# Shorter routing, earlier slots in layer 0, and gate and up products on the two column halves of the array

**Profile.** How to read it: one execution, slowest core, us unless ns; L and a number is a source line. 1 busy time by engine, 2 the same in 40 slices (tenths; PEclk the granted TensorE clock), 3 DMA queues, 4 the chain that set the end, 5 groups by cost and what they waited for, 6 DMA issues and landing times.

```text
span 1412.3 us, 21454 instructions
## 1 busy us (share of the span) xinstructions
PE 1381.2 (98%) x8934; PEld 862.8 (61%) x8934; DVE 425.7 (30%) x1187; ACT 219.0 (16%) x501; POOL 39.7 (3%) x70
## 2 busy tenths in 40 slices
PE   6999999999999999999999999999999999999997
PEld 4557789755555555555545677986555555555553
DVE  2577724511111111111147772242111111111112
ACT  2224330221000000000022333012110000000001
POOL 0000000000000000000000000000000000000000
PEclk9999999999999999999999999999999999999999
DMA  9946884999999999999997467537999999999995
GB/s 371 385 176 238 317 344 178 394 406 405 423 427 426 428 429 428 427 429 429 425 397 276 178 262 276 238 119 316 405 411 427 426 428 428 428 429 427 429 428 221
DMA packets 62591, 509.80 MB, mean 361 GB/s; under 512 B 7872, under 2 KB 10688, under 8 KB 31808
## 3 DMA queue, kind: packets, MB, share of 16 engines
q1 hardware_dynamic: 60224, 507.82, 87.4%
q10 hardware_dynamic: 2304, 1.10, 0.3%
HBM read 507.81 MB, written 1.05 MB: 360 GB/s over the span
## 4 chain that ended last, share of the span: by engine, by line
PE 85%; DMA 7%; DVE 4%; issue 2%; ACT 1%; SPq 0%; ACTq 0%; DVEq 0%
PE bank L1664 31%; PE bank L1685 15%; PE bank L1455 8%; PE bank L1697 8%; PE bank L1528 5%; PE bank L1563 4%; PE bank L1544 4%; DMA extra<-in_w_up_dram 3%; DMA ring<-in_w_up_dram 3%; PE bank L1653 2%; DMA ring<-in_w_in_dram 2%; PE bank L1673 1%; PE bank L1511 1%; PE bank L1493 1%; PE bank L1675 1%
## 5 line engine op out<-in xcount | busy, mean ns | idle before, releaser
L1664 PE MATMUL bank<-ring,hT 128*64 128x256 f32 x3296 | 389.3, 390 | 0.8 <-DMA ring<-in_w_up_dram 0.8
L1664 PEld LDWEIGHTS bank<-ring,hT 128*64 128x64 f32 x3296 | 236.1, 134 | 132.8 <-issue 9.9
L1287 DVE SCALAR_TENSOR_TENSOR work<-work,bank 128x256 f32<-128x256 f32 x64 | 27.0, 421 | 479.6 <-ACT work L902 479.6
L1685 PE MATMUL bank<-ring,work 128*64 128x512 f32 x688 | 157.1, 598 | 0.7 <-ACT work L906 0.7
L1697 PE MATMUL bank<-work,hT 64*128 64x256 f32 x1024 | 127.8, 389 | 2.0 <-DVE hT L1295 2.0
L1455 PE MATMUL bank<-ring,hT 128*128 128x512 f32 (+1 forms) x320 | 126.9, 556 | 0.5 <-DMA ring<-in_w_in_dram 0.5
L1295 DVE COPY hT<-bank 128x512 f32<-128x512 f32 x64 | 44.3, 692 | 257.8 <-PE bank L1685 257.8
L1697 PEld LDWEIGHTS bank<-work,hT 64*128 64x128 f32 x1024 | 93.6, 186 | 37.1 <-issue 24.3
L1528 PE MATMUL bank<-hT,ring 128*128 128x256 f32 x512 | 116.0, 380 | 0.0
L1528 PEld LDWEIGHTS bank<-hT,ring 128*128 128x128 f32 x512 | 94.8, 190 | 12.2 <-issue 0.7
L1685 PEld LDWEIGHTS bank<-ring,work 128*64 128x64 f32 x688 | 45.6, 136 | 88.5 <-issue 87.6
(11 more groups left out here) (192 smaller groups left out, 967.0 us busy)
## 6 DMA issues: line engine op xcount, KB each, us to landing
ring<-in_w_gate_dram SPq DMA_DIRECT2D x63, 2048.0 KB, 18.7
ring<-in_w_down_dram SPq DMA_DIRECT2D x43, 2048.0 KB, 20.6
ring<-in_w_up_dram SPq DMA_DIRECT2D x42, 2048.0 KB, 19.5
ring<-in_w_ada_dram SPq DMA_DIRECT2D x24, 2048.0 KB, 12.9
extra<-in_w_up_dram SPq DMA_DIRECT2D x22, 2048.0 KB, 19.5
extra<-in_w_down_dram SPq DMA_DIRECT2D x21, 2048.0 KB, 19.5
ring<-in_w_in_dram SPq DMA_DIRECT2D x16, 2048.0 KB, 18.0
ring<-in_w_out_dram SPq DMA_DIRECT2D x4, 2048.0 KB, 15.8
```

The source lines that it names most:

```text
L1287: dve.scalar_tensor_tensor(th[:, j], th[:, j], 1.0, bank[GU + j][:, 0:256], ALU.add, ALU.mult).then_inc(s_swish, 1)
L1664: ins = pe.matmul(dst[64 * half:64 * half + 64, g * 256:g * 256 + 256], xb[:, cc, :], wv[:, cc, :, half, :], start=(cc == 0 and g == 0), s ...
L1685: ins = pe.matmul(bank[DOWN][64 * out_half:64 * out_half + 64, :], hx[:, j, v * P + 64 * half:v * P + 64 * half + 64], wv[:, m, :, out_hal ...
```

**Starting point.**

| | us |
|---|---|
| median of 3 runs | 1416.89 (1414.74 to 1418.05) |
| profiled execution's own time | 1414.1 |
| its span | 1412.3 |
| TensorE busy | 1381.2 (98%) |
| gate and up matmuls, L1664 | 389.3 (ring) and 80.0 (extra) |
| down matmuls, L1685 | 157.1 and 76.7 |
| combine matmuls, L1697 | 127.8 |
| all transfers | 509.80 MB, mean 361 GB/s |
| steady expert, start to start | 13.5 |
| first gather (L1653 x32), layer 0 and layer 1 | 5.62 and 3.81 |
| granted clock at 255 to 265 us, layer 0's routing | 0.72 |
| one of the first experts, with gather | 15.6 |

**Task.**

```python
mod = cond @ w_ada[l] + b_ada[l]                  # sh1, sc1, gt1, sh2, sc2, gt2
h = modulate(rms_norm(x, g_mix[l]), sh1, sc1)
x = x + gt1 * hybrid_mixer(h, ...)                # (sig(ga) * (ya@w_pa) + sig(gb) * (yb@w_pb)) @ w_out
h = modulate(rms_norm(x, g_ffn[l]), sh2, sc2)
probs = softmax(h @ w_router)                     # 256 x 32, 4 groups of 8
g_sel = argmax(sum of the top 2 of each group)
top_w, top_j = top_k(probs in g_sel, 2); top_w /= sum(top_w)
for each expert e, on the tokens that chose it:
    y = (silu(h @ w_gate[l, e]) * (h @ w_up[l, e])) @ w_down[l, e]   # 1024x512, 1024x512, 512x1024
x = x + gt2 * (sum of top_w * y)
```

**Change tried.** Gate and up become one product: for each of the eight row chunks, one matmul of 512 columns for gate into partitions 0 to 63 and one for up into partitions 64 to 127, in place of two of 256 columns for each. One semaphore releases both weight slots, and both pieces are waited for ahead of the first matmul. tanh and the products after it work on 64 partitions by 512 columns. The gather parts of the first experts come after the product. In the routing a scan finds the first maximum, where a multiplication and a maximum did; the sums for the places are fewer, the rank sums come after the gather, the gather matrix is signalled for each half of the tokens. In layer 0 the pieces 13 to 15 of w_ada are summed with those before them, so that TensorE multiplies one piece there and not four; most of these sums stand within the merge, the order in which the slots are handed to the experts follows, and the filler grows from 7 to 14 matmuls.

```diff
-WARM = (12, 8, (28, 62), 4)
+WARM = (12, 8, (58, 62), 4)
...
-CARRIED = (5, 6, 7, 9, 10, 11, 19, 21, 22, 23)
+CARRIED = (5, 6, 7, 9, 10, 11, 13, 14, 15, 19, 21, 22, 23)
...
-        early = 0 if IN_ROUTE[l] else 3
-        table = rest[:early] + [RING, RING + 1] + rest[early:]
+        if IN_ROUTE[l]:
+            pb, out0, out1, a12, a13, a14, a15 = rest
+            table = [RING, RING + 1, a12, pb, a13, a14, out0, out1, a15]
+        else:
+            table = rest[:3] + [RING, RING + 1] + rest[3:]
...
-                return {"wg": s_gd, "wu": s_ud, "wd": s_yd}[k], NE * l + it[2] + 1
+                return {"wg": s_gu, "wu": s_gu, "wd": s_yd}[k], NE * l + it[2] + 1
...
-                def tanh_gate(e, j, s_done, s_tanh):
+                def tanh_gate(e, j, s_done, s_tanh, s_free=None):
                     act.wait_ge(s_done, e + 1)
-                    act.activation(th[:, j], bank[GU + j][:, 0:256], ACT.Tanh, scale=0.5).then_inc(s_tanh, 1)
+                    if s_free is not None and not (isinstance(e, int) and e == 0):
+                        act.wait_ge(s_free, e)
+                    act.activation(th[0:64, :], bank[GU + j][0:64, :], ACT.Tanh, scale=0.5).then_inc(s_tanh, 1)
...
-                    if isinstance(e, int) and e < 6 and e != 1:
+                    tanh_gate(n, j, s_gu, s_th, s_sw)
+                    if isinstance(e, int) and e < 6:
                         tokens_out(e)
-                    tanh_gate(n, j, s_ud, s_th)
-                    if isinstance(e, int) and e == 0:
-                        tokens_out(1)
                     hidden_T(n, j, s_hd, s_hx)
...
+            def ada_carry(n):
+                cp = ADA[n][2]
+                weights_wait(dve, ("ada", n))
+                dve.wait_ge(s_asum, SUMMED.index(n))
+                wt = ada_rows(n)
+                dve.scalar_tensor_tensor(wt[:, 0, :], wt[:, 0, :], cond[:, 2 * cp:2 * cp + 1], ada_rows(n - 1)[:, 0, :],
+                                         ALU.mult, ALU.add).then_inc(s_carry, 1)
+
             def ada_sum(n):
                 cp = ADA[n][2]
                 weights_wait(dve, ("ada", n))
                 wt = ada_rows(n)
                 if n in CARRIED:
-                    dve.wait_ge(s_asum, SUMMED.index(n))
-                    dve.scalar_tensor_tensor(wt[:, 0, :], wt[:, 0, :], cond[:, 2 * cp:2 * cp + 1], ada_rows(n - 1)[:, 0, :],
-                                             ALU.mult, ALU.add).then_inc(s_carry, 1)
                     dve.wait_ge(s_carry, CARRIED.index(n) + 1)
...
-                for a in IN_ROUTE[l]:
+                for a in IN_ROUTE[l][3:]:
+                    ada_carry(a)
                     ada_sum(a)
...
+                for a in IN_ROUTE[l][:1]:
+                    ada_sum(a)
...
+                    if IN_ROUTE[l] and q % 2 == 0:
+                        ada_carry(IN_ROUTE[l][1 + q // 2])
+                    elif IN_ROUTE[l]:
+                        ada_sum(IN_ROUTE[l][1 + q // 2])
...
-                    link(dve.tensor_tensor(tg(4), tg(4), d, ALU.mult))
-                    link(dve.tensor_reduce(col(5), tg(4), AX.X, ALU.max))
-                    link(dve.tensor_tensor(tg(onehot), tg(4), bc(5), ALU.is_equal))
+                    link(dve.tensor_tensor_scan(rt[:, 5, :], keep, rt[:, 4, :], 0.0, ALU.mult, ALU.add))
+                    link(dve.scalar_tensor_tensor(rt[:, onehot, :], rt[:, 5, :], 1.0, rt[:, 4, :], ALU.is_equal, ALU.mult))
 
                 first_max(0, 6, 8)
                 link(dve.scalar_tensor_tensor(rt[:, 7, :], rt[:, 8, :], -4.0, rt[:, 0, :], ALU.mult, ALU.add))
                 first_max(7, 9, 10)
+                dve.tensor_tensor(rt[:, 15, :], rt[:, 8, :], rt[:, 10, :], ALU.add)
                 link(dve.tensor_tensor(col(11), col(6), col(9), ALU.add))
                 link(dve.tensor_reduce(rt[:, 12, 0:TT], grp(11), AX.X, ALU.max))
                 link(dve.tensor_tensor(grp(13), grp(11), rt[:, 12, 0:TT].unsqueeze(2).to_broadcast([P, TT, NG]), ALU.is_equal))
-                link(dve.tensor_tensor(grp(13), grp(13), desc[:, 0:NG].unsqueeze(1).to_broadcast([P, TT, NG]), ALU.mult))
-                link(dve.tensor_reduce(rt[:, 12, 0:TT], grp(13), AX.X, ALU.max))
-                link(dve.tensor_tensor(grp(14), grp(13), rt[:, 12, 0:TT].unsqueeze(2).to_broadcast([P, TT, NG]), ALU.is_equal))
-                link(dve.tensor_tensor(tg(8), tg(8), bc(14), ALU.mult))
-                link(dve.tensor_tensor(tg(10), tg(10), bc(14), ALU.mult))
-                dve.tensor_tensor(rt[:, 15, :], rt[:, 8, :], rt[:, 10, :], ALU.add).then_inc(s_sel, 1)
+                link(dve.tensor_tensor_scan(col(12), keep_group, col(13), 0.0, ALU.mult, ALU.add))
+                link(dve.scalar_tensor_tensor(col(14), col(12), 1.0, col(13), ALU.is_equal, ALU.mult))
+                dve.tensor_tensor(tg(15), tg(15), bc(14), ALU.mult).then_inc(s_sel, 1)
                 dve.wait_ge(s_sel, l + 1)
-                for t in range(TT):
-                    ins = dve.tensor_tensor_scan(cum[:, t, 1:NE + 1], ones[:, 0:NE], rt[:, 15, t * NE:(t + 1) * NE], 0.0,
-                                                 ALU.mult, ALU.add)
-                ins.then_inc(s_cum, 1)
-
+                link(dve.tensor_tensor(rt[:, 2, 0:NE], rt[:, 15, 0:NE], rt[:, 15, NE:2 * NE], ALU.add))
+                dve.tensor_tensor_scan(cum[:, 1:NE + 1], ones[:, 0:NE], rt[:, 2, 0:NE], 0.0,
+                                       ALU.mult, ALU.add).then_inc(s_cum, 1)
+                dve.tensor_tensor(tg(8), tg(8), bc(14), ALU.mult)
+                dve.tensor_tensor(tg(10), tg(10), bc(14), ALU.mult)
...
+                def gather_matrix(t, cols):
+                    link(dve.tensor_scalar(sel_t[:, t, cols], iota[:, cols], rt[:, 5, t:t + 1], None, ALU.is_equal))
+                    return dve.scalar_tensor_tensor(sel_s[:, t, cols], iota[:, cols], rt[:, 12, t:t + 1], sel_t[:, t, cols],
+                                                    ALU.is_equal, ALU.add)
+
+                gather_matrix(0, slice(0, P)).then_inc(s_S, 1)
+                gather_matrix(1, slice(0, P)).then_inc(s_S2, 1)
...
-                dve.scalar_tensor_tensor(th[:, j], th[:, j], 1.0, bank[GU + j][:, 0:256], ALU.add, ALU.mult).then_inc(s_swish, 1)
+                dve.scalar_tensor_tensor(th[high, :], th[low, :], 1.0, bank[GU + j][low, :], ALU.add, ALU.mult).then_inc(s_swish, 1)
                 dve.wait_ge(s_swish, e + 1)
-                dve.scalar_tensor_tensor(hs[:, j].rearrange("p (v n) -> p n v", v=2), th[:, j].rearrange("p (n v) -> p n v", v=2),
-                                         0.5, bank[GU + j][:, 256:512].rearrange("p (n v) -> p n v", v=2),
-                                         ALU.mult, ALU.mult).then_inc(s_hid, 1)
+                quads = lambda a: a.rearrange("p (q m) -> p m q", m=4)
+                for half, rows in ((0, low), (1, high)):
+                    m = slice(2 * half, 2 * half + 2)
+                    ins = dve.scalar_tensor_tensor(hs[rows, j].rearrange("p (v q) -> p v q", v=2), quads(th[high, :])[:, m, :], 0.5,
+                                                   quads(bank[GU + j][high, :])[:, m, :], ALU.mult, ALU.mult)
+                ins.then_inc(s_hid, 1)
...
-                pe.matmul(ps(g)[:, 0:NE], upper, sel[:, 0:NE], start=True, stop=False, skip_group_check=True)
+                pe.matmul(ps(g)[:, 0:2 * NE], upper, sel, start=True, stop=False, skip_group_check=True)
                 pe.matmul(ps(g)[:, NE:2 * NE], ones, sel[:, 0:NE], start=False, stop=False, skip_group_check=True)
-                pe.matmul(ps(g)[:, NE:2 * NE], upper, sel[:, NE:2 * NE], start=False, stop=False, skip_group_check=True)
                 pe.wait_ge(s_cum, l + 1)
-                for t in range(TT):
-                    ins = pe.matmul(ps(g)[:, 0:2 * NE], ones, cum[:, t, 0:NE].unsqueeze(1).to_broadcast([P, 2, NE]),
-                                    start=False, stop=(t == TT - 1), skip_group_check=True)
-                full_inc(ins, g)
-
-                g = ("START", l)
-                begin(g)
-                for t in range(TT):
-                    pe.matmul(ps(g)[:, NE:2 * NE], ones, sel[:, t * NE:(t + 1) * NE], start=(t == 0), stop=(t == TT - 1),
-                              skip_group_check=True)
-                for t in range(TT):
-                    ins = pe.matmul(ps(g)[:, 0:NE], ones, cum[:, t, 0:NE], start=False, stop=(t == TT - 1),
-                                    skip_group_check=True)
-                full_inc(ins, g)
-
-                g = ("RANK", l)
-                begin(g)
-                pe.matmul(ps(g)[:, 0:NE], upper, sel[:, 0:NE], start=True, stop=True, skip_group_check=True)
-                pe.matmul(ps(g)[:, NE:2 * NE], ones, sel[:, 0:NE], start=False, stop=False, skip_group_check=True)
-                ins = pe.matmul(ps(g)[:, NE:2 * NE], upper, sel[:, NE:2 * NE], start=False, stop=True, skip_group_check=True)
```

(152 more changed lines are left out.)

14 lines of the change are left out of this document (removed).

**Predicted.** Loads, saturated from the seventh expert on, were taken to set the end. Layer 0 -5 + 2.9 + 3.35 = +1.3, layer 1 -3 + 2.9 + 3.35 = +3.3, +4.6 us in all: 1421 us, range 1412 to 1428.

**Outcome.** New time over old: 1.0021, so close to no change.

The changed kernel takes 1418.09 us (median of 20 runs, 1414.98 to 1420.78) against 1415.97 us of the kernel before in the same comparison (20 runs, 1410.27 to 1419.22). The ratio is 1.0021, interval 1.0012 to 1.003: slower by 2 to 4 us, 0.2%.

A forecast was written before the change was run, and what follows sets the result against it.

The forecast's parts named there:

- The late release: Later experts: gate slot released with up slot, at 7.2 instead of 3.8 us; saturated transfer stream starts about 2.9 us later.
- The tail: Each layer's end: after the last up weights land, 7.2 us of product follow where 3.85 did, +3.35 us.
- The earlier start: First six experts and routing: gate and up start the seventh expert 3 us (layer 1) and 5 us (layer 0) sooner.
- The shorter routing: Routing ahead of the gather: loses about five dependent steps and some small matmuls, about 2.5 us less a layer.
- a wait on a gather part: First experts: second expert waits on its gather; with the rank copy this takes 1 us off the routing gain.
- The clock: Layer 0's first gather, 5.62 us against 3.81 in layer 1: lower clock there, added filler may give some back.
- The freed slots: Layer 0: they fill early, but the next slot still comes with the first expert's product; they bring next to nothing.
- The sum: Both layers: start, late release and tail give +1.3 us in layer 0, +3.3 in layer 1, +4.6 in all.
- The strongest way to the other side: First experts: transfers keep more backlog, late gate slot costs nothing, whole stream moves forward, 1411 us; faster given 0.2.

**Why the prediction came out in its range, and which of its terms were off.**

**The main cause.** A layer of experts ends with the landing of its last up weights and with the product that can only then run, not with TensorE's own pace. The new gate and up product is 0.39 us faster an expert (7.41 to 7.02 us), and TensorE spends that on waits for up weights: 36.3 us, where it had waited 1.8. Two things that come with the product make the kernel slower. Gate's slot is handed back only with up's, so the transfers of the later experts come later; and nothing of the last product can run ahead of the last landing. Together, and less the earlier start that the faster product brings, they cost 8.2 us: with the old product put back and the rest of the change kept, the kernel took 1411.34 us, 0.37% under the kernel before, and with the new one 0.21% over it. That TensorE has slack in the changed kernel was shown outright: 21 us more of matmuls in the later experts moved the time by nothing (ratio 1.0016 against 1.0021). By the Trainium skill (Perfetto Trace Analysis, Roofline) a single core is bound by its 16 DMA engines at about 435 GB/s; the trace agrees, with 428 GB/s through the later experts of both kernels.

**The late release.** It was forecast that gate's slot, released with up's, delays the saturated stream by 2.9 us a layer against the seventh expert. The mechanism was right and its size too small. The load that waits for the sixth expert's gate slot is issued 3.8 us later against the seventh expert's start, in both layers, and the last up weights land 4.8 and 4.2 us later (347.0 and 346.7 us after that expert's start, before it was 342.2 and 342.5). Two more profiles with the same product, one with extra matmuls and one with the old slot order, have 4.5 and 3.3, and 4.1 and 2.6; the mean of the three is 4.5 in layer 0 and 3.4 in layer 1. The prediction gives no working for its 2.9, and why layer 0 loses more than the 3.8 us of the issue stays open. Alone in the kernel before, the late release cost 6.8 us (1.0048, 1.0029 to 1.0067). In that kernel a gather part still stands between the two products of the first experts, and the same load comes 5.8 us later.

**The tail.** Forecast +3.35 us in each layer, since the last gate product can't run ahead of the last up weights: measured 7.1 to 7.2 us between landing and product's end, against 3.9, so 3.2 to 3.3. Waiting for both pieces in the kernel before, with nothing else changed, cost 8.1 us (1.0057, 1.0041 to 1.0072), 3.7 and 3.6 in the two layers by the trace.

**The earlier start.** Forecast: the seventh expert starts 3 us (layer 1) and 5 us (layer 0) sooner after the mixer; the trace shows 3.5 and 5.8. The parts were less well sized than the sums. The product brings 2.2 us over the first six experts, not 1.5 (layer 0, 105.1 us from the mixer's end to the seventh expert with the old product put back, 102.9 with the new one): it takes 7.02 us, not the 7.16 taken over from the down product. The shorter routing brings less than the 2.5 us forecast: where the clock is full, the first gather starts 13.7 and 13.3 us after the mixer's end with it, and 14.9 us without. As forecast there is a wait on a gather part, 1.64 us in each layer; it is the first expert's down product that waits, behind the second expert's gather part. The rest of layer 0's gain, 2.9 us, is the clock: the kernel before has a dip of the granted clock there (0.50 from 260 to 265 us, in the changed kernel 1.00), and takes 108.7 us from the mixer's end to the seventh expert; with the same instructions and no dip it is 105.8, in the profile of the run that waits for both pieces. The forecast took 2 us for it.

**The clock.** Where the dip falls is not fixed. The three profiles with the shorter filler have it in one layer each, twice in layer 0 and once in layer 1. The four with the longer filler have none in layer 0, and one of them, with the old product, has it in layer 1. This fits the forecast that more filler holds up the clock, but no run changed the filler alone, so it is not shown. The times go with the clock: in 36 runs of the kernel before, the three with a mean granted clock of 0.993 took 1418.4 us on average and the five with 0.999 took 1411.5. At one and the same clock the change costs more than the medians say: in the comparison with the old slot order, four runs at 0.997 took 1413.8 us in the kernel before and four 1418.8 us in the changed kernel with that order, 5.0 us apart, where the ratio of all runs gives 2.7. By this estimate, from a few runs, some 2 us of loss are covered by a higher clock in the changed kernel's runs.

**The freed slots.** Forecast: next to nothing. With the old slot order back in the changed kernel the ratio was 1.0019 against 1.0021. Nine slots are full either way when the first product ends, and the tenth piece can't be asked for sooner; the early ones only leave a hole behind them (25 GB/s from 265 to 275 us, 393 with the old order). In layer 1 the kernel before has such a hole too, 3 GB/s from 955 to 960 us, in its first expert: there the transfers are not at work without a break.

**The sum.** Layer 0: -5.8 + 4.8 + 3.3 = +2.3 us; layer 1: -3.5 + 4.2 + 3.2 = +3.9. A stretch that opens layer 1's mixer is 1.4 us shorter, which the prediction did not have, so the two traces give +4.8 us (+3.7 with the mean landings of three profiles); the runs say 3.0 (1.7 to 4.2). The profiled run of the changed kernel, 1420.78 us, is the slowest of its twenty, and that of the kernel before, 1414.1, lies under its median: the changed one is 1.85 us late already at the mixer's end of layer 0, with a granted clock of 0.77 against 0.85 from 30 to 36 us. The forecast was +4.6, with +1.3 and +3.3 for the layers. So its mechanism held, and part of its closeness is luck: it read the start, the late release and the clock each too small, and these nearly cancelled. The strongest way to the other side, a reserve of pieces that makes the late release free, is excluded by the run in which that release alone cost 6.8 us.

**What to carry to other kernels.**

Where transfers are saturated, as in the later experts here, a faster product gains nothing; what counts is when it releases its slots and what it must wait for first. Before two operands are fused into one product, ask when each slot was handed back, and what work ran ahead of the last landing. The time from issue to landing told which side leads: in the kernel before it stays at 10 us through the first experts, where the slots pace the stream, and grows to 38 us in the later ones, where the stream sets the end, although TensorE shows hardly a wait. Slots freed early brought nothing here, because the slot after them came no sooner. And before two small differences are compared, look at the granted clock of each run: here the same kernel's runs at the lowest and the highest clock lay 7 us apart, more than the change moved it.

**What the runs showed that was not expected.**

- Matmuls that alternate between the two column halves take less time for the same columns when each of them is longer: 32 records of 512 columns take 7.02 us, 64 of 256 columns 7.41. The busy time of TensorE's weight loads fell from 862.8 to 714.7 us in all.
- The three profiles with the old routing have a gap of 1.2 to 1.4 us in the middle of the mean-square matmuls that open layer 1 (the kernel before: 2.80 us of them from 715.72, then 1.38 us put down to "issue", for which the profile shows no cause, then 1.27). The four profiles with the new routing do not (3.81 us in one piece), whichever product they have. What it is was not tried. It is the 1.4 us of the sum above.
- The transfers' busy share hardly tells a paced stream from a saturated one: in the kernel before it was 0.99 at 403 GB/s in the first experts and 1.01 at 428 in the later ones.
